# Layer norms taken one token tile at a time, and a first unit that multiplies the two token tiles in turn

## The edit

The norm is made one token tile after the other, with one root per tile; the pieces of x are now transposed in the order tile 0, tile 0, tile 1, tile 1. The first piece is transposed ahead of the last part of `last_rows`. The first unit of a feed-forward net multiplies tile 0 with all of its weights, then tile 1. In the last step of a feed-forward net the hidden values are formed by token tile, and there ScalarE splits the next unit's weights after the hidden values and after a first, small square root, where it did so before the hidden values until now. The runs of `keep_busy` between the stages are replaced by shorter ones inside the first unit. `HID_DONE` and the like only count the semaphores anew.

```diff
-NORM_FILL, MERGE_FILL, H1_FILL, H1_TURN_FILL, H2_FILL, TURN_FILL = 20, 18, 25, 8, 17, 5
+MIX_FILL, TILE_FILL, H1_FILL, H1_TURN_FILL, H2_FILL, TURN_FILL = 10, 4, 25, 8, 17, 5
-        PIECES = [(0, 0), (1, 0), (0, 1), (1, 1)]
+        PIECES = [(0, 0), (0, 1), (1, 0), (1, 1)]
...
+            def tile_product(slot, tile, k, b, i):
+                c = k * 256 + tile * P
+                wh, wl = whi[:, slot, c:c + P], wlo[:, slot, c:c + P]
+                sl = slice(i * P, (i + 1) * P)
+                both = bank(b).rearrange("p (a t) -> p a t", t=T)[:, :, sl]
+                low = bank(b, T + i * P, T + (i + 1) * P)
+                if k == 0:
+                    nc.tensor.matmul(both, wh, xT[:, k, :, sl], start=True, stop=False)
+                    return nc.tensor.matmul(low, wl, xThi[:, k, sl], start=False, stop=False)
+                nc.tensor.matmul(low, wl, xThi[:, k, sl], start=False, stop=False)
+                return nc.tensor.matmul(both, wh, xT[:, k, :, sl], start=False, stop=k == KD - 1)
+
             def first_unit(rnd, slot, n):
-                for j in range(3):
-                    turn_piece(n, j)
-                for half in range(2):
-                    pe.wait_ge(xTlo_done, n * 4 + (2 * half + 2))
-                    if half == 0:
-                        weights_ready(rnd, slot)
-                    for tile in range(2):
-                        for k in range(4 * half, 4 * half + 4):
-                            last = wide_product(slot, tile, k, tile)
-                        if (half, tile) == (0, 0):
-                            turn_piece(n, 3)
+                turn_piece(n, 1)
+                weights_ready(rnd, slot)
+                for i in range(TT):
+                    if i == 1:
+                        keep_busy(TILE_FILL)
+                        turn_piece(n, 2)
+                        turn_piece(n, 3)
+                    for half in range(2):
+                        pe.wait_ge(xTlo_done, n * 4 + (2 * i + half + 1))
+                        for tile in range(2):
+                            for k in range(4 * half, 4 * half + 4):
+                                last = tile_product(slot, tile, k, tile, i)
                 last.then_inc(used, 1)
...
             def first_turned_unit(rnd, slot, b, n):
-                for j in range(3):
-                    turn_piece(n, j)
-                pe.wait_ge(xThi_done, n * 4 + 2)
+                turn_piece(n, 1)
+                keep_busy(MIX_FILL)
+                turn_piece(n, 2)
+                pe.wait_ge(xThi_done, n * 4 + 3)
                 weights_ready(rnd, slot)
                 high_products(slot, 0, range(4), outs[0], False)
                 turn_piece(n, 3)
                 high_products(slot, 1, range(4), outs[1], False)
...
             def last_rows(units, parts, before, n):
...
                 part(0, 0)
                 part(0, 1)
-                if third_first:
-                    part(0, 2)
                 part(1, 0).then_inc(y0_done, 1)
                 part(1, 1).then_inc(y0_done, 1)
-                if not third_first:
-                    part(0, 2)
+                part(0, 2)
                 part(1, 2).then_inc(y0_done, 1)
                 part(0, 3).then_inc(used, 1)
+                if n is not None:
+                    turn_piece(n, 0)
                 part(1, 3).then_inc(used, 1)
...
-                ffn(lay, l * 2, l * 3)
-                keep_busy(NORM_FILL)
+                ffn(lay, l * 2, l * 3, l * 3 + 1)
...
         def _(act):
+            def split_stream(n, base, o):
+                norm_root(n - 1, 0)
+                split_piece(n, 0)
+                split_piece(n, 1)
+                turn(base, o)
+                norm_root(n - 1, 1)
+                split_piece(n, 2)
+                split_piece(n, 3)
...
-            def norm(n):
-                act_fn(spare[:, :], eps[:, 0:1], ACT.Sqrt)
-                act.wait_ge(mv_done, n + 1)
-                act_fn(std[:, :, 0], mv[:, :, 1], ACT.Sqrt, bias=eps[:, 0:1]).then_inc(std_done, 1)
+            def norm_root(n, i):
+                act.wait_ge(mv_done, n * TT + i + 1)
+                act_fn(std[:, i, :], mv[:, i, 1:2], ACT.Sqrt, bias=eps[:, 0:1]).then_inc(std_done, 1)
...
+                step(FFN_STEPS // 2 - 1, 0)            # in the loop before: rest_of(1), turn(30), hid_hi, turn(31)
+                count = (f + 1) * FFN_STEPS
+                rest_of(0, base, UNITS_FFN - 4)
+                turn(base, UNITS_FFN - 4)
+                silu(count)
+                rest_of(1, base, UNITS_FFN - 3)
+                for i in range(TT):
+                    hid_hi_tile(0, count, f, i)
+                act_fn(spare[:, :], eps[:, 0:1], ACT.Sqrt)
+                turn(base, UNITS_FFN - 3)
...
         def _(dve):
+                def root(i):
+                    dve.wait_ge(std_done, n * TT + i + 1)
+                    v.reciprocal(rstd[:, i, :], std[:, i, :])
+                    dve.drain()
+                    v.tensor_scalar(newt[:, i:i + 1], rstd[:, i, :], rstd[:, i, 0:1], var[:, i, 0:1], ALU.mult, ALU.mult)
+                    dve.drain()
+                    v.scalar_tensor_tensor(rstd[:, i, :], newt[:, i:i + 1], 1.5, rstd[:, i, :], ALU.add, ALU.mult)
+                    dve.drain()
+
+                def normed(i):
+                    moments(i).then_inc(mv_done, 1)
+                    dve.drain()
+                    v.tensor_scalar(var[:, i, :], mv[:, i, 1:2], LN_EPS, -0.5, ALU.add, ALU.mult)
+                    if i == 0:
+                        dve.wait_ge(rows_in, n * 32 + 32)
+                    centred(i, 0)
+                    last = centred(i, 1)
+                    root(i)
+                    for h in range(2):
+                        ins = scaled(i, h)
+                        if then != "block2":
+                            ins.then_inc(x_done, 1)
+
                 summed(0, 0)
                 summed(0, 1)
-                moments(0)
-                centred(0, 0)
-                centred(0, 1)
+                normed(0)
                 summed(1, 0)
+                if then == "ffn":
+                    stream_lo(n + 1, 0)
                 summed(1, 1)
-                moments(1).then_inc(mv_done, 1)
-                v.tensor_scalar(var[:, :, 0], mv[:, :, 1], LN_EPS, -0.5, ALU.add, ALU.mult)
-                centred(1, 0)
-                dve.wait_ge(std_done, n + 1)
-                v.reciprocal(rstd[:, :, 0], std[:, :, 0])
...
-                for j in range(3):
-                    piece(j)
-                if then == "ffn":
-                    stream_lo(n + 1, 0)
-                    stream_lo(n + 1, 1)
-                centred(1, 1)
-                piece(3)
+                if then == "ffn":
+                    stream_lo(n + 1, 1)
+                normed(1)
                 for j in range(2 if then == "ffn" else 0, 4):
                     stream_lo(n + 1, j)
...
+                def last_step(alone):
+                    count = (f + 1) * FFN_STEPS
+                    turn(base, UNITS_FFN - 5)
+                    gate_sum(count)
+                    turn(base, UNITS_FFN - 4)
...
+                    tile_hidden(0)
+                    tile_hidden(1)
+                    tile_lo(0)
+                    tile_lo(1)
...
+                    turn(base, UNITS_FFN - 3)
```

More of the change, by code:

```diff
@@ L554, in build @@
         FFN_DONE = DEPTH * 2 * FFN_STEPS
+        HID_DONE = DEPTH * 2 * (FFN_STEPS + 1)
         XT_DONE = 4 * (N_H2 + 1)
@@ L714, in pe_block2 @@
             mod_sums(0, 0)
-            pe.wait_ge(mv_done, 3 * DEPTH)
+            pe.wait_ge(mv_done, 3 * DEPTH * TT)
             mod_sums(1, 4)
@@ L1022, in turn_hidden @@
                 if EARLIER[n] is not None:
-                    pe.wait_ge(hlo_done, FFN_DONE + EARLIER[n] + 1)
+                    pe.wait_ge(hlo_done, HID_DONE + EARLIER[n] + 1)
                 if width == SLOTS:
-                    pe.wait_ge(hid_done, FFN_DONE + n + 1)
+                    pe.wait_ge(hid_done, HID_DONE + n + 1)
                     for f in range(4):
@@ L1043, in outputs @@
                     if j == 4:
-                        pe.wait_ge(hlo_done, FFN_DONE + n + 1)
+                        pe.wait_ge(hlo_done, HID_DONE + n + 1)
                         if m == 0 and n >= 1:
@@ L1318, in gate_rows @@
                 if EARLIER[n] is not None:
-                    act.wait_ge(hid_done, FFN_DONE + EARLIER[n] + 1)
+                    act.wait_ge(hid_done, HID_DONE + EARLIER[n] + 1)
                 elif m == 0:
@@ L2021, in turned_hidden @@
                 if width == SLOTS:
-                    dve.wait_ge(hhi_done, FFN_DONE + n + 1)
+                    dve.wait_ge(hhi_done, HID_DONE + n + 1)
                     v.tensor_tensor(lo.rearrange("p f s -> p (f s)"), bank(T_BANK[m]),
@@ L2261, in first_turned_unit @@
                 outs = [bank(b, 0, T), bank(b, T)]
```

(140 more changed lines are left out.)

32 lines of the change are left out of this document (7 added, 25 removed).

## What the kernel has to compute

```python
def layer_norm(x, g, b):
    mu = jnp.mean(xf, axis=-1, keepdims=True)
    var = jnp.mean(jnp.square(xf - mu), axis=-1, keepdims=True)
    y = (xf - mu) * lax.rsqrt(var + LN_EPS)
    return (y * g + b)

def swiglu(x, w1, w2):
    g, u = jnp.split(x @ w1, 2, axis=-1)
    return (jax.nn.silu(g) * u) @ w2

def first_block(x, ...):
    for l in range(DEPTH):                                   # DEPTH = 2
        x = layer_norm(ALPHA * x + 0.5 * swiglu(x, ffn_w1[l, 0], ffn_w2[l, 0]), ln_g[l, 0], ln_b[l, 0])
        mix = hybrid_mixer(x, w_in[l], ...)
        x = layer_norm(ALPHA * x + mix, ln_g[l, 1], ln_b[l, 1])
        x = layer_norm(ALPHA * x + 0.5 * swiglu(x, ffn_w1[l, 1], ffn_w2[l, 1]), ln_g[l, 2], ln_b[l, 2])
    return x                                                 # 256 tokens x 1024; D_FF = 2816
```

## Baseline

| | |
|---|---|
| time, median of 3 runs | 1832.57 us (1831.94 to 1832.64) |
| span of the profiled execution | 1829.7 us (its own time was not given) |
| TensorE matmul busy | 1783.0 us, 97% |
| VectorE busy | 1386.9 us, 76% |
| ScalarE busy | 989.2 us, 54% |
| granted TensorE clock, mean | 0.997 |
| chain of waits that ended last | TensorE 73%, VectorE 15%, issue 4%, ScalarE 3% |
| one half row of a tile in a norm: sum / statistics / centring / scaling (VectorE, 24 each) | 680 / 695 / 746 / 748 ns, median |
| VectorE: mean of one split of a weight unit (`wlo`) | 2290 ns |
| ScalarE: mean of one split of a weight unit (`whi`) | 1911 ns |

### One profiled run, no edit

How to read it: one execution, slowest core, us unless ns; L and a number is a source line. 1 busy time by engine, 2 the same in 40 slices (tenths; PEclk the granted TensorE clock), 3 DMA queues, 4 the chain that set the end, 5 groups by cost and what they waited for, 6 DMA issues and landing times.

```text
span 1829.7 us, 28047 instructions
## 1 busy us (share of the span) xinstructions
PE 1783.0 (97%) x10854; PEld 1570.4 (86%) x10854; DVE 1386.9 (76%) x1543; ACT 989.2 (54%) x953; POOL 60.0 (3%) x99
## 2 busy tenths in 40 slices
PE   9999999999999999999999999999999889999998
PEld 8888899998888888888999988888899668787786
DVE  7655786857778766557868577887768878879988
ACT  6555465634544454445655335544433636869984
POOL 1000000000000000000000000000100010000001
PEclk9999999999999999999999999999999899999999
DMA  7555455564677655554555637775534009989994
GB/s 261 203 188 201 154 178 177 187 251 138 230 275 265 240 180 181 190 187 159 184 185 196 233 126 252 272 278 205 173 116 139 24 8 349 371 321 395 422 381 172
DMA packets 58417, 395.69 MB, mean 216 GB/s; under 512 B 7016, under 2 KB 7392, under 8 KB 12752
## 3 DMA queue, kind: packets, MB, share of 16 engines
q1 hardware_dynamic: 48800, 350.31, 53.0%
q0 software_dynamic: 9504, 44.00, 7.2%
q10 hardware_dynamic: 16, 0.01, 0.0%
HBM read 386.94 MB, written 7.36 MB: 216 GB/s over the span
## 4 chain that ended last, share of the span: by engine, by line
PE 73%; DVE 15%; issue 4%; DVEq 3%; ACT 3%; ACTq 1%; DMA 0%; SPq 0%
PE ps L2207 14%; PE ps L2191 7%; PE ps L2193 7%; PE ps L2192 7%; PE ps L2206 7%; PE ps L2307 3%; PE ps L2308 3%; PE ps L2311 3%; DVE wlo L2671 3%; DVE wlo L1743 3%; PE ps L2204 2%; DVE mod L2799 2%; PE ps L990 2%; PE ps L992 1%; PE ps L991 1%
## 5 line engine op out<-in xcount | busy, mean ns | idle before, releaser
L2671 DVE TENSOR_TENSOR wlo<-raw,whi 128x2048 fp32r<-128x2048 f32 x235 | 536.0, 2290 | 189.2 <-ACT whi L2496 187.2
L2496 ACT ACTIVATE whi<-raw 128x2048 fp32r<-128x2048 f32 x235 | 449.2, 1911 | 281.3 <-PE ps L2193 104.0
L2207 PE MATMUL ps<-xT,whi 128*128 128x512 f32 x1232 | 439.3, 396 | 0.0
L2206 PE MATMUL ps<-xT,wlo 128*128 128x256 f32 x1232 | 344.0, 279 | 0.1
L2207 PEld LDWEIGHTS ps<-xT,whi 128*128 128x128 f32 x1232 | 231.2, 188 | 47.5
L2191 PE MATMUL ps<-xT,whi 128*128 128x256 f32 x912 | 258.2, 283 | 0.0
L2192 PE MATMUL ps<-xT,whi 128*128 128x256 f32 x912 | 258.1, 283 | 0.0
L2193 PE MATMUL ps<-xT,wlo 128*128 128x256 f32 x912 | 258.1, 283 | 0.0
L2206 PEld LDWEIGHTS ps<-xT,wlo 128*128 128x128 f32 x1232 | 232.3, 189 | 8.8 <-DVE xT L2690 1.0
L2520 ACT ACTIVATE rest<-ps 128x512 f32<-128x512 f32 x88 | 52.6, 597 | 243.8 <-PE ps L2207 243.8
L2191 PEld LDWEIGHTS ps<-xT,whi 128*128 128x128 f32 x912 | 175.1, 192 | 0.0
(11 more groups left out here) (591 smaller groups left out, 3365.8 us busy)
## 6 DMA issues: line engine op xcount, KB each, us to landing
raw<-stream SPq DMA_DIRECT2D x236, 1024.0 KB, 4.9
raw<-experts SPq DMA_DIRECT2D x64, 1024.0 KB, 7.8
mod<-experts SPq DMA_DIRECT2D x32, 1024.0 KB, 7.6
adaraw<-ada POOLq DMA_DIRECT2D x24, 1024.0 KB, 5.2
yd<-lnrow POOLq DMA_DIRECT2D x7, 512.0 KB, 7.3
lnrow<-ln_g POOLq DMA_DIRECT2D x6, 512.0 KB, 5.3
lnrow<-ln_b POOLq DMA_DIRECT2D x6, 512.0 KB, 7.4
yd<-lnrow POOLq DMA_DIRECT2D x10, 256.0 KB, 6.5
```

The source lines that it names most:

```text
L2206: nc.tensor.matmul(bank(b, T), wl, xThi[:, k, :], start=False, stop=False)
L2207: return nc.tensor.matmul(bank(b), wh, both, start=False, stop=k == KD - 1)
L2496: act_fn(whi[:, slot, :], raw[:, slot, :], ACT.Copy).then_inc(hi_done, 1)
L2671: v.tensor_tensor(wlo[:, slot, :], raw[:, slot, :], whi[:, slot, :].bitcast(F32), ALU.subtract).then_inc(lo_done, 1)
```

## Forecast, written ahead of the run

Between stages VectorE was taken to set the time, with TensorE otherwise full. Mixer entries 10.8, next layer 3.9 and second block 4.2 summed to 19 us slower, giving 1851 us, 8 in 10 between 1841 and 1860.

## Timing with the edit

The edit cost 1.2% of the run time.

The changed kernel takes 1854.05 us (median of 4, 1851.81 to 1855.57) against 1832.26 us before, measured beside it: ratio 1.0119, 95% interval 1.0107 to 1.0131. It is 21.8 us slower. The profiled execution took 1854.98 us, its span is 1853.3 us.

The account below looks back on a forecast made before the run.

Parts of the forecast that it names:

- the late split and its price: At all four feed-forward net ends, table load, small root and ScalarE's late split move VectorE's first sum +3.1 us.
- the mixer's entry: Entry to the mixer: waiting for a tile 1 piece, transposes and a split; +5.4 us with the 3.1, twice.
- entries from a mixer: Mixer to feed-forward net: no late split; tile 0 starts early, tile 1 ends VectorE's chain as before; about 0, twice.
- the entries of the next layer and of the second block: Entry between layers costs 3.1 + 0.8 = 3.9 us; the second block's entry about 4.2 us.
- The term that was left out of the sum: TensorE idles about 5 us ahead of the rows' last part; if its granted clock falls, more is lost; no size.
- The rival: Feed-forward entries save 2 to 3 us each, late split hides behind other waits: about 1826 us; faster by over 0.2%: 0.10.

## Review

### Why the prediction was right

**The main cause of the outcome.** The changed kernel is 21.8 us slower (1854.05 against 1832.26 us) because, at the four ends of a feed-forward net, ScalarE splits the next 1 MB of weights only after the hidden values and after loading the square root's table. VectorE must split the same weights before it may begin the layer norm. Before the change its split followed straight on its hidden values; after it, VectorE idles 2.90 us there. With that one split put back ahead of the hidden values, and all else of the change kept, the kernel took 1836.7 us, 17.4 us less. Its cost has two parts:

- *The delay itself, about 10 us.* The kernel before with the late split alone (and more zero matmuls to hold the clock) took 1842.0 against 1832.2 us, 9.8 us more; its first sum started 2.5 us later at the first norm. Half of it is the table load and the small root behind it: with the small square root moved behind the split, VectorE's wait was 1.38 instead of 2.90 us.
- *The clock, 7.5 to 8 us.* The delay also stretched TensorE's gap ahead of the first transposed piece to 5.02 us; with the early split it was 1.83. In the long gap the granted clock fell from 1.00 to 0.50, 1.2 GHz, for about 6.8 us, and the work behind the gap, transposes and the last part of the rows, ran at half speed on the path: at the first norm VectorE waited 1.74 us for it and 0.59 us more for the second root. Take the time from VectorE's first sum of a norm to TensorE's second weight unit of the next stage. With zero matmuls in the gaps at three of the four places, and an unchanged late split, it was 21.21 against 23.44, 20.83 against 23.07 and 20.01 against 21.47 us, 5.9 us less in all, and the kernel took 1847.8 us, 6.3 less. At the fourth place, ahead of the second block, the same fall (0.51 over 6 us) was not filled; there the entry took 30.44 us, and 28.41 with the split early and the clock up, 2.0 us. That is 8.0 us by the traces; of the measured 21.8, the 9.8 of the delay and the 4.5 told below leave 7.5. The Trainium skill, TensorE: Matmul & The Clock Gate, What's actually happening, says that "the default state is throttled, and activity releases the throttle". The trace agrees: the fall came while TensorE was idle, and the clock was back at 1.00 after some microseconds of matmuls at 0.50.

What is left is 4.5 us, the price of the norm by token tile itself (1836.7 against 1832.2 us). The traces bear it out: with the split early, the six entries are together 4.3 us longer than before. Up to 1 us of the 4.5 may be the clock all the same, for in half of the ten executions of that kernel its mean was a little lower (0.993 or 0.994 against 0.995 to 0.997) and the time 1.3 us longer.

**Right: the late split and its price.** The forecast said that load, root and split would push the first sum 3.1 us back at four places, 12.4 us. The mechanism held step by step: the timeline after puts the end of ScalarE's split at 192.53 us where 192.2 was forecast, and the first sum at 194.78 where 194.6 was. The size was somewhat high, for 0.7 us of that shift was only that this execution came to the step later (VectorE's split of the unit ahead started at 183.21 instead of 182.54 us), so that the delay was 2.6 us; in the kernel before, the late split alone moved the first sum by 2.5 us and cost 9.8 us in all. For the price of a table change the Trainium skill, ScalarE: Activation LUTs, What ACT_TABLE_LOAD costs, gives about 1283 ns for the load and 1380 ns more for a drain; here the load took 1.28 us, began 0.02 us after the operation ahead of it had ended, and the next operation began 1.29 us after the load did, so that no row here shows the second part.

**Right in direction, somewhat high in size: the mixer's entry.** The forecast said that the mixer must now wait for a piece of tile 1, which comes after all of that tile's centring, and for transposes and a split behind it: 2.3 us on top of the late split. With the split early and the clock up, the way from first sum to second unit took 21.20 and 20.82 us against 19.08 and 19.05: 2.1 and 1.8 us. These two entries are 3.9 of the 4.5 us that the norm by tile itself costs.

**Right: entries from a mixer.** Forecast at 0, as the early work on tile 0 is eaten by the narrower matmuls of tile 1 behind the end of VectorE's chain. They are 0.4 us shorter each (19.99 against 20.44 and 20.01 against 20.45 us). Tile 0's matmuls begin early, at 1104.01, but the second unit only starts after tile 1, whose matmuls wait until 1111.30.

**Right: the entries of the next layer and of the second block,** apart from the clock. Forecast at 0.8 and 1.1 us beside the late split. With the split early they took 20.01 against 19.57 us, 0.4 more, and 28.41 against 27.54 us, 0.9 more; with the clock fallen 21.47 and 30.44 us, 1.9 and 2.9 more than before.

**The term that was left out of the sum.** That TensorE would idle about 5 us and that its clock might fall was said, but was given no price; it was 7.5 to 8 us. So 1851 came out close to 1854 in part by luck, because two errors offset each other: the priced terms, 19 us, were 4.7 us more than the 14.3 that they cost (9.8 for the late split, 4.5 for the rest), and the clock was missing from the sum. The forecast of a slower kernel, and of the late split as the main reason, was not luck.

**The rival.** That the late split would hide behind other waits, and the early work on tile 0 gain 2 to 3 us at each feed-forward entry, is out: the late split alone cost 9.8 us, and the entries from a mixer gained 0.4 us each.

**Open.** The parts do not add up to the last microsecond: 9.8 for the delay, 8.0 for the clock by the traces and 4.5 for the norm by tile make 22.3 us where 21.8 was measured. The delay was measured in the kernel before, where VectorE's wait was 2.63 us; in the changed kernel it is 2.90. And nobody filled the gap ahead of the second block, so its 2.0 us are read from traces of two kernels and not from a run of its own.

### What to carry to other kernels

When two engines hand a task on (here the two halves of splitting the weights), look at what the first does just before it: a table load that is moved out of the norm is only free where nobody waits for that engine, and in front of the hand-over here it cost 1.5 us each time, with the small root behind it. Work brought forward for one engine can open a gap in another one; where TensorE then idles for several microseconds, price the clock as well as the gap, and look at which of the work behind it is waited for. Doing one half of the data ahead pays only if the other half does not end later: at the entries from a mixer it moved the first matmul forward by about 5 us (from 14.00 to 8.92 us after the first sum) and the start of the next unit by only 0.4.

### What the runs showed of the hardware that had not been expected

In the changed kernel the clock fell inside the gap: TensorE was idle from 196.33 to 201.35 us, and the clock was 1.00 up to 199 and 0.50 from 200 to 206. With shorter gaps it could still fall, but later. With the table load moved behind the split, gaps of 3.51 and 1.99 us at the first mixer entry were both passed at 1.00, and the clock then averaged 0.60 over a stretch in which TensorE was busy all the time; at the two entries after that, it fell about 1 us behind a gap of 3.2 us. With zero matmuls ahead of the first piece (0.50 us of the gap left) and 10 ahead of the third (1.99 us left), it averaged 0.74 over a stretch in which TensorE worked for 3.31 of 4.00 us.

The length of the gaps alone does not tell whether it falls. With the split early again, gaps of 1.83 and 1.99 us at the same place were passed at 1.00 throughout, though the first was longer than the 0.50 us with which it fell. So one trace of one execution shows where the clock fell that time, and the windows behind a gap have to be read as well as those in it. With both gaps nearly closed (0.50 and 0.18 us left) the trace shows 1.00 at the three entries that were filled.
